# Moving the token tiles of five stages by 64 bytes in SBUF

## What was changed

The token buffer grows by 32 floats (128 bytes) per partition, so every buffer behind it lies 128 bytes further on; `raw` and `high`, in front of it, stay. Two views are cut from it: one at its start, as before, and one 16 floats (64 bytes) further on, `far`. The five stages with turned groups write and read their tokens in `far`, in their first straight group too; the three others use the old place. No instruction is added or removed.

```diff
-        xhl = sb("xhl", [P, DC, 2, SEQ], F32R)
+        tokens = sb("xhl", [P, DC * 2 * SEQ + 32], F32R)
+
+        def tokens_from(o):
+            return tokens[:, o:o + DC * 2 * SEQ].rearrange("p (c two t) -> p c two t", c=DC, two=2)
+        xhl, far = tokens_from(0), tokens_from(16)
         xh, xl = xhl[:, :, 0, :], xhl[:, :, 1, :]
+
+        def halves(s):
+            x = far if s.far else xhl
+            return x[:, :, 0, :], x[:, :, 1, :]
...
                         if whole:
-                            nc.tensor.matmul(o, high[t % HIGHS][:, cols], xhl[:, k0 + kk, :, :].rearrange("p two t -> p (two t)"), start=(k0 + kk == 0), stop=False)
+                            nc.tensor.matmul(o, high[t % HIGHS][:, cols], far[:, k0 + kk, :, :].rearrange("p two t -> p (two t)"), start=(k0 + kk == 0), stop=False)
                         else:
-                            nc.tensor.matmul(o[:, 0:SEQ], high[t % HIGHS][:, cols], xh[:, k0 + kk, :], start=(k0 + kk == 0), stop=False)
-                            nc.tensor.matmul(o[:, 0:SEQ], high[t % HIGHS][:, cols], xl[:, k0 + kk, :], start=False, stop=False)
+                            nc.tensor.matmul(o[:, 0:SEQ], high[t % HIGHS][:, cols], far[:, k0 + kk, 0, :], start=(k0 + kk == 0), stop=False)
+                            nc.tensor.matmul(o[:, 0:SEQ], high[t % HIGHS][:, cols], far[:, k0 + kk, 1, :], start=False, stop=False)
...
-                        mm = nc.tensor.matmul(o[:, 0:SEQ], low[t % RAWS][:, cols], xh[:, k0 + kk, :], start=False, stop=(k0 + kk == k - 1))
+                        mm = nc.tensor.matmul(o[:, 0:SEQ], low[t % RAWS][:, cols], far[:, k0 + kk, 0, :], start=False, stop=(k0 + kk == k - 1))
...
-                    tile_products(pe, t, tb, xh, xl, before)
+                    tile_products(pe, t, tb, *halves(s), before)
...
         def x_high(act, s, tb, hs=range(2)):
+            xh, _ = halves(s)
...
         def x_low(dve, s, tb, hs=range(2)):
+            xh, xl = halves(s)
...
         class TurnedUp:
+            far = True
...
         class ShortConv:
+            far = False
```

## The computation

```python
def swiglu(x, w_gate_up, w_down):
    gate, up = jnp.split(x @ w_gate_up, 2, axis=-1)
    return (jax.nn.silu(gate) * up) @ w_down          # x 256x1024, w_gate_up 1024x5632

def _conv_ffn(h, w_up, conv_w, w_down):
    u = h @ w_up
    u = lax.conv_general_dilated(u, conv_w[:, None, :], window_strides=(1,),
                                 padding=((CONV_WIDTH - 1, 0),),
                                 dimension_numbers=('NWC', 'WIO', 'NWC'),
                                 feature_group_count=u.shape[-1])
    a, b = jnp.split(u, 2, axis=-1)
    return (jax.nn.silu(a) * b) @ w_down

# order: ffn, short_conv_mixer, ffn, ffn, gated_deltanet_mixer, ffn, (nsa + rwkv mixer), conv_ffn
```

## Where the time went without the edit

| | |
|---|---|
| median of 3 executions | 1609.94 us (1608.79 to 1609.98) |
| profiled execution, first to last instruction (the profile gives its span only) | 1607.3 us |
| granted TensorE clock, mean | 1.000 of full |
| VectorE busy | 1046.0 us (65%) |
| ScalarE busy | 906.1 us (56%) |
| chain that ended last, by engine | PE 91%, DVE 5%, ACT 2%, issue 1% |
| DMA, mean over the span | 163 GB/s |

### Its profile

How to read it: one execution, slowest core, us unless ns; L and a number is a source line. 1 busy time by engine, 2 the same in 40 slices (tenths; PEclk the granted TensorE clock), 3 DMA queues, 4 the chain that set the end, 5 groups by cost and what they waited for, 6 DMA issues and landing times.

```text
span 1607.3 us, 27808 instructions
## 1 busy us (share of the span) xinstructions
PE 1590.6 (99%) x11143; PEld 1348.8 (84%) x11143; DVE 1046.0 (65%) x1600; ACT 906.1 (56%) x1383; POOL 268.8 (17%) x233
## 2 busy tenths in 40 slices
PE   9999999999999999999999999999999999999999
PEld 7888888888888888887777888888887787799997
DVE  6665576766556664588766566655657855869873
ACT  6565455655546654596555456554557632566652
POOL 2221001122101220024031001220040200014320
PEclk9999999999999999999999999999999999999999
DMA  8665565666556666553222347666453312556552
GB/s 281 191 190 186 188 202 177 190 185 193 189 180 206 187 190 192 186 158 96 89 80 93 105 144 224 191 190 196 145 174 118 93 29 93 163 178 184 184 184 92
DMA packets 209250, 261.90 MB, mean 163 GB/s; under 512 B 21803, under 2 KB 145122, under 8 KB 209122
## 3 DMA queue, kind: packets, MB, share of 16 engines
q1 hardware_dynamic: 208834, 259.60, 51.7%
q10 hardware_dynamic: 288, 0.52, 0.1%
HBM read 259.01 MB, written 1.05 MB: 162 GB/s over the span
## 4 chain that ended last, share of the span: by engine, by line
PE 91%; DVE 5%; ACT 2%; issue 1%; DMA 0%; SPq 0%; POOL 0%; DVEq 0%; ACTq 0%
PE acc L491 14%; PE acc L493 13%; PE acc L492 13%; PE acc L524 9%; PE acc L530 6%; PE aux L524 5%; PE tr L524 5%; PE tr L530 3%; PE aux L530 3%; DVE low L464 1%; PE acc L527 1%; PE acc L526 1%; PE aux L491 1%; ACT high L454 1%; PE aux L493 1%
## 5 line engine op out<-in xcount | busy, mean ns | idle before, releaser
L464 DVE TENSOR_TENSOR low<-raw,high 128x1024 fp32r<-128x1024 f32 (+1 forms) x488 | 591.7, 1224 | 346.3 <-ACT high L454 345.5
L454 ACT ACTIVATE high<-raw 128x1024 fp32r<-128x1024 f32 (+1 forms) x488 | 507.8, 1049 | 336.4 <-PE acc L493 170.6
L524 PE MATMUL acc<-xhl,high 128*128 128x512 f32 x640 | 201.3, 396 | 0.0
L491 PE MATMUL acc<-high,xhl 128*128 128x512 f32 (+2 forms) x464 | 190.4, 410 | 1.3 <-DVE low L464 0.5
L491 PE MATMUL acc<-high,hh 128*128 128x512 f32 x472 | 184.9, 392 | 0.0
L493 PE MATMUL acc<-high,hl 128*128 128x512 f32 x472 | 183.8, 389 | 0.0
L492 PE MATMUL acc<-low,hh 128*128 128x512 f32 x472 | 183.7, 389 | 0.0
L493 PE MATMUL acc<-high,xhl 128*128 128x512 f32 (+2 forms) x464 | 178.7, 385 | 0.0
L492 PE MATMUL acc<-low,xhl 128*128 128x512 f32 (+2 forms) x464 | 177.9, 383 | 0.0
L530 PEld LDWEIGHTS acc<-xhl,low 128*128 128x128 f32 x800 | 145.2, 189 | 28.3
L530 PE MATMUL acc<-xhl,low 128*128 128x256 f32 x800 | 158.0, 279 | 0.0
(11 more groups left out here) (526 smaller groups left out, 2734.1 us busy)
## 6 DMA issues: line engine op xcount, KB each, us to landing
raw<-in_ffn_w_gate_up SPq DMA_DIRECT2D x350, 256.0 KB, 3.1
raw<-in_ffn_w_down SPq DMA_DIRECT2D x176, 256.0 KB, 3.0
raw<-in_gdn_w_in SPq DMA_DIRECT2D x96, 256.0 KB, 3.0
raw<-in_ffn_up SPq DMA_DIRECT2D x88, 256.0 KB, 3.1
raw<-in_w_in SPq DMA_DIRECT2D x72, 256.0 KB, 2.9
raw<-in_sc_w_in SPq DMA_DIRECT2D x48, 256.0 KB, 3.1
raw<-in_ffn_down SPq DMA_DIRECT2D x44, 256.0 KB, 2.9
raw<-in_gdn_w_out SPq DMA_DIRECT2D x32, 256.0 KB, 2.9
```

Source lines behind the costliest of these rows:

```text
L454: nc.scalar.activation(high[t % HIGHS][:, 0:n], raw[t % RAWS][:, 0:n], ACT.Copy).then_inc(high_ready, 1)
L464: nc.vector.tensor_tensor(low[t % RAWS][:, 0:n], raw[t % RAWS][:, 0:n], high[t % HIGHS][:, 0:n].bitcast(F32), ALU.subtract).then_inc(low_r ...
L491: nc.tensor.matmul(o, a, wh, start=(k0 + kk == 0), stop=False)
L524: nc.tensor.matmul(o, high[t % HIGHS][:, cols], xhl[:, k0 + kk, :, :].rearrange("p two t -> p (two t)"), start=(k0 + kk == 0), stop=False)
```

## Timing with the edit

About level: a run takes 0.23% more time than it did.

The changed kernel is a little slower: 1612.66 us median (1612.27 to 1613.41, 14 runs) against 1609.07 us (1608.36 to 1609.98, 14 runs) for the kernel before; the ratio is 1.0023, 95% interval 1.0015 to 1.003. The profiled executions span 1610.6 and 1607.3 us at a granted TensorE clock of 1.0 in both.

The account below looks back on a forecast made before the run. The prediction took TensorE to bound the kernel. From 1610 us if nothing changed, its one term, 14 us off the turned sets (46 us if the whole excess went), led to a forecast of 1597 us, range 1568 to 1616.

Parts of the forecast that it names:

- TensorE bounds the kernel: Whole kernel: TensorE is busy 99% of the span, and turned-group matmuls follow one another without a gap.
- it can move the end only if the place of the streamed tokens sets how fast a turned matmul runs: Turned groups: only streamed tokens' place relative to weights loaded at the same time could change the time; no instruction changes.
- the streamed tokens' distance to the weights changes the turned rate: Turned groups: moving the streamed tokens may bring a set from 0.6975 us to the straight 0.680 us; faster had chance 0.5.
- 14 us for this term: Turned sets of the SwiGLU stages and last stage: 800 x 0.0175 us saved, all on the path.
- The comparison with the straight rate: Turned set against three straight matmuls, 1536 columns each: 0.6975 us against 0.680 us, taken as the possible gain.
- the operands' roles: Turned matmuls start 0.234 us apart, straight ones 0.227; some steady excess was laid to reads meeting in SBUF.
- a worse place for the streamed tokens (1624 us): Turned groups: 64 bytes make the reads collide more often, losing 17.5 ns a set, 1624 us; slower had chance 0.2.
- a fixed cost of each instruction or of the accumulators: Turned matmuls: the excess comes from these, so nothing changes, 1610 us; within 0.2% had chance 0.3.

## Afterwards

### Why the prediction was wrong

The forecast was 1597 us, faster; the kernel became 3.6 us slower, 1612.66 us against 1609.07. That this lies inside the stated range of 1568 to 1616 us is luck: no step of the prediction leads to a time there.

Two words used below: a straight matmul has tokens or hidden tokens as its stationary operand and streams weights; a turned one has weights as its stationary operand and streams tokens. A turned set is two matmuls of 512 columns and two of 256.

**Main cause.** The change makes the token buffer 128 bytes longer, and so moves the hidden tokens `hh` and `hl`, which lie behind it, 128 bytes away from the weight tiles. In the down-projections the hidden tokens are loaded as stationary operand while weights are streamed, and at this distance each 512-column matmul takes longer: 395 ns mean duration instead of 389, 232 ns from start to start instead of 227. With the buffer lengthened and the tokens left in their old place the kernel took 1617.52 us against 1608.94, so this side effect alone costs 8.6 us. Three groups of 472 matmuls at 5 to 6 ns more are 7 to 8.5 us; 192 more in the last mixer, with stationary tiles in the same buffer, add about 1 us.

**"TensorE bounds the kernel" was right.** It is busy 99% of the span before and after, and both parts of the change went into the time in full: +8.6 and -5.2 us measured one by one make +3.4, and the whole measured +3.6.

**The step that failed: "it can move the end only if the place of the streamed tokens sets how fast a turned matmul runs".** The prediction looked only at the operand that was moved on purpose. The change moves everything behind the buffer too, and the down-projections read their hidden tokens from there; the prediction put this at nothing without a reason. The place of the stationary operand matters as much, and 1416 matmuls depended on it (3 x 472), more than the 1280 turned ones of 512 columns.

**Right in direction: the streamed tokens' distance to the weights changes the turned rate.** With the tokens moved by 64 bytes and the buffers behind kept in place modulo 1024 bytes, the kernel took 1603.71 us against 1608.94, and the 512-column turned matmuls fell from 396 to 392 ns.

**Mis-sized: 14 us for this term.** It assumed that each of 800 turned sets would fall by 17.5 ns, from 0.6975 us to the straight rate of 0.680 us. The 640 sets of the four SwiGLU stages went to 0.690, from 0.6965 over 20 sets: 6.5 ns each, 4.2 us. The 160 sets of the convolution stage, which the prediction gave the same time, took 0.720 us and fell by 13.5 ns (20 sets: 14.40 us before, 14.13 after), 2.2 us. The first, straight group of each of the five stages loses, because there the same tokens are stationary: 240 matmuls went from about 390 to 395 ns, 1.2 us. That makes 5.2 us net, as measured. The comparison with the straight rate was no measure of what the distance is worth, because the straight groups were themselves at the better of their distances: 128 bytes off it they need 232 ns from start to start, close to the 234 ns that the prediction read for turned ones and laid to the operands' roles.

**The rival that was named, a worse place for the streamed tokens (1624 us), did not happen;** the loss came from an operand that it did not mention. The other rival, a fixed cost of each instruction or of the accumulators with no change of time, is out as the only cause: instructions and accumulators are the same in all these kernels, and the rates changed with the places.

**What the cause is not.** It is not the address of `hh` by itself: with weights, tokens and hidden tokens all moved by 128 bytes the kernel took 1608.7 us, as before. It is not another compute engine: in a stretch near the end where VectorE, ScalarE and GpSimd are idle, straight matmuls stand 226.7 ns apart in the kernel before and 232.5 ns apart with only the longer buffer. It is not DMA: in another stretch, with no DMA traffic, the two distances are the same again.

**What stays open.** TensorE's own two reads, of the tile being loaded and of the tile being streamed, are what is left as the place of the conflict, but a matmul without a weight load beside it was not tried, so this is inferred. Also open is why the two roles differ: for stationary tokens 0, 256 and 512 bytes were best and 32, 64 and 128 bytes cost about the same, while for streamed tokens 64 bytes gained 6.5 ns a set, 32 bytes 3 ns, and 128 bytes nothing.

### What to carry to other kernels

Where TensorE is the bound and every matmul has its own weight load, treat the distance modulo 256 bytes between stationary and streamed tiles as a tuning knob, and try it for each role: here it was worth 0.9% on a turned set (0.690 us for 0.6965) and 2.6% on a straight matmul (226.7 ns for 232.5). Judge by the time from start to start over many matmuls, not by the mean duration of one group. When one buffer is moved or lengthened, list what lies behind it and keep that in its place modulo 256 bytes; here 1024 bytes of padding instead of 128 turn a loss of 3.6 us into a gain of 5.2 us.

### What the runs showed of the hardware that was not expected

The time of a matmul depended on where its two operands lie relative to each other. Straight 512-column matmuls had a mean duration of 389 ns at 0, 256 and 512 bytes off the old distance, and 395 to 396 ns at 32, 64 and 128 bytes. Turned ones went the other way in mean duration: 395 to 396 ns at 0, 256 and 512 bytes, and 390, 392 and 392 ns at 32, 64 and 128 bytes. Their time for a whole set was 0.6965 us at 0 and 128 bytes, 0.6935 at 32 and 0.690 at 64. The recorded weight loads did not show it (188 ns for `hl` before and after); the matmuls did.

The Trainium skill, "TensorE: Matmul & The Clock Gate", section "Step-by-step: what each phase is for", says that TensorE has two independent read ports into SBUF, one for the streamed operand and one for weight loads. The Trainium skill, "SBUF — State Buffer", section "Who interferes with whom", says that only the port pair shared by VectorE and GpSimd causes contention. By these a change of distance would change nothing; the runs here do not agree, with 232.5 instead of 226.7 ns from start to start at 128 bytes, in a stretch in which VectorE and GpSimd were idle.
